# Order of the first norms, transposes and small exponentials in a hybrid decoder layer

## The edit

Six instead of four tiles are normed and transposed ahead of the first step; tiles 6 and 7 follow among steps 1 to 4, where tiles 4 to 7 followed among steps 0 to 4. On ScalarE the two small exponentials (`a_neg`, `esink`, 128x16 each) are moved from step 4 to the start, ahead of all norms, and with them stands the wait for all of the small loads that ScalarE issues (`cst2`, whose last one is `gn`). That wait stood between the first four norms and step 0.

```diff
     def pe_front():
         pe.wait_ge(*at('dve.one', 'const'))
-        for t in range(4):
+        for t in range(6):
             pe_norm('in', t, FR)
         for n in range(NX):
             g, cc = ORDER[n]
             m = n - NP
-            if n == 4:
-                pe_norm('in', 7, FR)
...
             pe_xb(n)
             if n >= 2:
                 pe_xtr(n - 2)
-            if 1 <= n < 4:
-                pe_norm('in', 3 + n, FR)
+            if 2 <= n < 4:
+                pe_norm('in', 4 + n, FR)
...
         for i in range(4):
             act.dma_start(out=hvs[:, i, :], in_=hv[i].partition_broadcast(128)).then_inc(*sig('cst2', by=16))
         act.dma_start(out=gn, in_=gnorm.partition_broadcast(128)).then_inc(*sig('cst2', 'all', by=16))
+        act.wait_ge(*at('cst2', 'all'))
+        act.activation(out=a_neg, in_=hvs[:, 1, :], func=AF.Exp).then_inc(*sig('act.step', 'aexp'))
+        act.activation(out=esink, in_=hvs[:, 3, :], func=AF.Exp).then_inc(*sig('act.step', 'esink'))
         act.wait_ge(*at('dve.one', 'const'))
-        for t in range(5):
-            if t < 4:
+        for t in range(7):
+            if t < 6:
                 act_norm_a('in', t)
             if t >= 1:
                 act_norm_b('in', t - 1)
-        act.wait_ge(*at('cst2', 'all'))
...
             act_xb(n)
-            if n < 4:
-                act_norm_a('in', 4 + n)
-                act_norm_b('in', 4 + n)
+            if 1 <= n < 3:
+                act_norm_a('in', 5 + n)
+                act_norm_b('in', 5 + n)
             if n >= 1:
                 act_xc(n - 1)
...
-            if n == 4:
-                act.activation(out=a_neg, in_=hvs[:, 1, :], func=AF.Exp).then_inc(*sig('act.step', 'aexp'))
-                act.activation(out=esink, in_=hvs[:, 3, :], func=AF.Exp).then_inc(*sig('act.step', 'esink'))
...
         dve.memset(eps_t, EPS).then_inc(*sig('dve.one', 'const'))
-        for t in range(4):
+        for t in range(6):
             dve_rstd('in', t)
             if t >= 1:
                 dve_nT('in', t - 1)
-        dve_nT('in', 3)
+        dve_nT('in', 5)
...
-            if 2 <= n < 5:
-                dve_nT('in', 2 + n)
-            if n == 4:
-                dve_nT('in', 7)
+            if 3 <= n < 5:
+                dve_nT('in', 3 + n)
             if n - 3 in NA:
                 dve_nT('in', NA[n - 3])
             dve_conv(n)
-            if n < 4:
-                dve_rstd('in', 4 + n)
+            if 1 <= n < 3:
+                dve_rstd('in', 5 + n)
```

## What the kernel has to compute

```python
def rmsnorm(x, w):
    xf = x.astype(jnp.float32)
    y = xf * lax.rsqrt(jnp.mean(xf * xf, axis=-1, keepdims=True) + EPS)
    return (y * w.astype(jnp.float32)).astype(x.dtype)

def mixer(h, pos, ssm0, conv0, kbuf, vbuf, lp):      # h = rmsnorm(x, norm_mix)
    proj = h @ lp['w_in']
    z, xbc, dt_raw, q, k, v = jnp.split(proj, [s1, s2, s3, s4, s5], axis=-1)
    xbc, conv_new = causal_conv(xbc, conv0, lp['conv_w'], lp['conv_b'])   # 4 taps, bias, silu
    ...
    a = -jnp.exp(lp['a_log'].astype(jnp.float32)).reshape(SSM_GROUPS, SSM_REP)
    y, ssm_new = ssd_scan(...)
    att = swa_banded(q, k, v, sinks)                 # softmax with exp(sink) in its sum
    out = jnp.concatenate([y, att.reshape(b, T, ATT_WIDTH)], axis=-1) @ lp['w_out']
    return out, ssm_new, conv_new, k_new, v_new

def layer(x, ...):
    x = x + mixer(rmsnorm(x, lp['norm_mix']), ...)
    x = x + cross_attn(rmsnorm(x, lp['norm_x']), mk, mv, lp)
    x = x + ffn(rmsnorm(x, lp['norm_ffn']), lp)
```

## Baseline

| what | value |
|---|---|
| measured, three runs | 2096.56, 2293.64, 2309.94 us (median 2293.64) |
| the profiled execution's own time | 2097.88 us |
| span of its slowest core (core 1) | 2096.8 us |
| spans of the eight cores | 2070.2 to 2096.8 us |
| TensorE (matmul) busy | 1808.1 us, 86% |
| VectorE busy | 830.0 us, 40% |
| ScalarE busy | 612.3 us, 29% |
| GpSimd busy | 319.0 us, 15% |
| first x/B/C step begins on TensorE (core 1) | 44.71 us |

### Profiler output for the unedited kernel

How to read it: one execution, slowest core, us unless ns; L and a number is a source line. 1 busy time by engine, 2 the same in 40 slices (tenths; PEclk the granted TensorE clock), 3 DMA queues, 4 the chain that set the end, 5 groups by cost and what they waited for, 6 DMA issues and landing times.

```text
span 2096.8 us, 33149 instructions; the slowest of 8 cores (2070.2 to 2096.8 us)
## 1 busy us (share of the span) xinstructions
PE 1808.1 (86%) x12380; PEld 1008.8 (48%) x12380; DVE 830.0 (40%) x1481; ACT 612.3 (29%) x918; POOL 319.0 (15%) x538
## 2 busy tenths in 40 slices
PE   2588898889874399895599999999999989999997
PEld 1244453434430144452344486446844764585464
DVE  1466765877756512507511132112301321141127
ACT  3798553555552200722910000000000000000004
POOL 0100113433320000022111001110201022011100
PEclk9799999999895599997899999999999999999999
DMA  9361255000068276559243336441643264145434
GB/s 236 71 141 48 47 82 89 1 1 1 1 99 270 74 150 124 124 86 151 42 70 60 56 51 106 74 73 26 92 80 61 38 105 68 34 62 103 79 81 170
DMA packets 72554, 174.41 MB, mean 83 GB/s; under 512 B 10544, under 2 KB 19504, under 8 KB 68784
## 3 DMA queue, kind: packets, MB, share of 16 engines
q0 software_dynamic: 55616, 111.24, 33.8%
q1 hardware_dynamic: 15776, 60.40, 8.8%
q10 hardware_dynamic: 1008, 0.67, 0.1%
HBM read 264.10 MB, written 21.42 MB: 136 GB/s over the span
## 4 chain that ended last, share of the span: by engine, by line
PE 66%; DMA 9%; DVE 8%; ACT 8%; issue 7%; POOL 1%; DVEq 0%; ACTq 0%; SPq 0%; POOLq 0%
PE ps L471 54%; DMA wu<-w_up 3%; PE ps L616 3%; ACT xn L1012 2%; PE ps L628 2%; DMA h0f<-sssm 2%; DVE cacc L1479 2%; PE ps L987 1%; DMA xine<-xpv 1%; PE ps L643 1%; DMA s_ssm<-h0f 1%; ACT L1015 1%; DMA wblk<-cmk 1%; ACT cacc L1043 1%; DVE rden L1825 1%
## 5 line engine op out<-in xcount | busy, mean ns | idle before, releaser
L471 PE MATMUL ps<-mixT,wg 128*128 128x512 bf16 (+1 forms) x2112 | 351.5, 320 | 14.1 <-DMA wu<-w_up 12.6
L471 PE MATMUL ps<-mixT,wu 128*128 128x512 bf16 (+1 forms) x2112 | 346.0, 317 | 0.0
L1372 ACT ACTIVATE sg<-ps 128x512 f32<-128x512 f32 x132 | 62.4, 473 | 894.7 <-PE ps L471 891.0
L471 PE MATMUL ps<-wd,aT 128*128 128x256 bf16 (+1 forms) x2736 | 306.7, 273 | 4.3 <-DVE aT L1409 3.7
L1409 DVE TENSOR_TENSOR aT<-sg,ps 128x512 bf16<-128x512 f32 x132 | 70.0, 532 | 584.2 <-PE ps L471 583.7
L471 PEld LDWEIGHTS ps<-wd,aT 128*128 128x128 bf16 (+1 forms) x2736 | 265.8, 99 | 44.5 <-issue 17.8
L471 PEld LDWEIGHTS ps<-mixT,wg 128*128 128x128 bf16 x2112 | 162.6, 99 | 185.7 <-issue 23.1
L1409 DVE TENSOR_TENSOR resid<-resid,ps 128x256 f32<-128x256 f32 (+1 forms) x378 | 170.1, 457 | 197.9 <-PE ps L471 193.3
L471 PEld LDWEIGHTS ps<-mixT,wu 128*128 128x128 bf16 x2112 | 161.3, 98 | 166.1
L471 PE MATMUL ps<-wblk,mixT 128*128 128x512 bf16 (+1 forms) x576 | 128.4, 384 | 1.1 <-ACT mixT L1221 1.1
L1479 DVE SCALAR_TENSOR_TENSOR cacc<-cbuf,cw,cacc 128x512 f32<-128x512 f32 x132 | 99.1, 751 | 74.1 <-ACT cacc L1043 64.3
(11 more groups left out here) (294 smaller groups left out, 2021.8 us busy)
## 6 DMA issues: line engine op xcount, KB each, us to landing
wg<-w_gate POOLq DMA_DIRECT2D x88, 256.0 KB, 7.9
wu<-w_up POOLq DMA_DIRECT2D x88, 256.0 KB, 11.4
wd<-w_down POOLq DMA_DIRECT2D x50, 320.0 KB, 5.5
xin<-xo SPq DMA_DIRECT2D x8, 1024.0 KB, 6.1
wblk<-w_out POOLq DMA_DIRECT2D x16, 512.0 KB, 15.3
h0f<-sssm SPq DMA_DIRECT2D x16, 512.0 KB, 6.5
s_ssm<-h0f SPq DMA_DIRECT2D x16, 512.0 KB, 4.6
xin<-xo SPq DMA_DIRECT2D x32, 256.0 KB, 9.2
```

The source lines that it names most:

```text
L471: i = pe.matmul(out, lhsT=lhs[k], rhs=rhs[k], start=(k == 0), stop=(k == n - 1))
L1372: act.activation(out=sg[k % 2][:, 0:gsz], in_=bank(B.of[('fg', n, c2, gi)])[:, 0:gsz], func=AF.Silu).then_inc(*sig('act.sg', n, c2, gi))
```

## Forecast, written ahead of the run

The prediction took the kernel, where the change acts, to be bound by the serial start from x tile to x/B/C steps. It summed 2096.6 + 25 for the later fifth step - 1.7 for exponentials to about 2120 us, range 2102 to 2138.

## Timing with the edit

The kernel now needs 0.98% more time.

| | before | changed |
|---|---|---|
| median of 9 runs each | 2096.56 us | 2114.82 us |
| ratio of undisturbed runs, 95% interval | 1 | 1.0098 [1.0070, 1.0127] |
| span of the slowest core in the profiled execution | 2096.8 us (core 1) | 2107.2 us (core 5) |
| first x/B/C step starts, mean of 8 cores | 45.4 us | 80.1 us |
| fifth step starts, mean of 8 cores | 92.1 us | 113.1 us |

The kernel became about 1% slower, some 20 us. (The first three runs before had a median of 2293.64 us because two of them fell into a slower state of the chip; the ratio leaves such runs out on both sides.)

What follows compares the result with a forecast made beforehand.

Steps and rivals of the forecast that it cites:

- the wait: ScalarE ahead of all norms: waiting for gn until 40.4 us plus 1.7 us of exponentials shifts the first norm 28.2 us.
- the give-back of the new order: Steps one to five: two norms fewer among them give back some 10 us, fifth step at about 117 us.
- The landing of gn: Small loads at the start: gn, issued at 4.2 us, still lands at 40.4 us; no less traffic ahead of it.
- The pace of the norms: Norms ahead of the first step: two xn buffers pace them at about 6.45 us a tile, six ending near 78 us.
- The order alone: Reordered norms without the wait: roughly nothing, since norms moved forward delay the first step by what they later save.
- The 1.7 us of exponentials: Table load of 1.28 us and two exponentials on ScalarE: added ahead of the norms, falling away behind the fifth step.
- Nothing absorbs the delay: Behind the fifth step: its 25 us delay reaches the end, as the front feeds everything and TensorE gates later weight loads.

Runs made afterwards that it cites:

- the short wait: Changed kernel, but the two rows the exponentials read are issued first on their own semaphore, the other small loads awaited after six norms; ratio to the kernel before 0.9994 [0.9980, 1.0008].

## Afterwards

### Why the prediction was right or wrong: the wait held, the give-back of the new order was mis-sized

**The cause.** The kernel became 1% slower because ScalarE, ahead of its first norm, waits for a semaphore that gn's load completes, and that load lands about 41 us after the start, while the first x tile landed at about 14 before. With this wait and the exponentials moved alone, the norms in their old order, the ratio was 1.0086 [1.0062, 1.0110]. With the norms reordered alone it was 0.9983 [0.9972, 0.9995]. With everything in place but the exponentials waiting only for their own two rows (landed by 10.4 us) it was 0.9994 [0.9980, 1.0008]. The whole change measured 1.0098 [1.0070, 1.0127].

**The forecast time.** 2120 us was forecast: 2096.6 us before, plus 25 us for a later fifth step, less 1.7 us for exponentials that leave the steps. 2114.82 us was measured, and by the ratio of 1.0098 the loss is 20.5 us where 23 us were forecast. The interval of the ratio, 0.70 to 1.27%, is 15 to 27 us and holds both, so that the times alone don't show a fault; the traces do.

**The step that failed: the give-back was too small.** The forecast had the first step 35 us later and the fifth 25, since two norms fewer among the steps would give back some 10 us. In the mean of the cores the first step slipped by 34.7 us and the fifth by 21.0, so 13.7 us came back. It is the new order that gives them back: with the norms reordered alone the first step came 10.7 us later and the fifth 2.9 us earlier, 13.6 us in all; with the wait and the exponentials moved alone it was 0.9 us (23.7 and 22.8 us late). The lines of the slowest cores show where. Before:

```profile
44.71 9.70 PE L471 MATMUL ps<-hTp,wxb 128*128 128x512 bf16 x32 [2.12 <-DVE hTp L1409]
...
51.05 0.60 ACT L1040 ACTIVATE cbuf<-ps 128x512 f32<-128x512 f32 x1 [10.59 <-PE ps L471]
...
78.98 2.00 ACT L1021 ACTIVATE xn<-xin,nst 128x2048 bf16<-128x2048 f32 x1 [0.36 <-DVE nst L1415]
```

In the changed kernel:

```profile
83.89 0.60 ACT L1038 ACTIVATE cbuf<-ps 128x512 f32<-128x512 f32 x1 [5.93 <-PE ps L471]
...
100.36 2.00 ACT L1019 ACTIVATE xn<-xin,nst 128x2048 bf16<-128x2048 f32 x1 [0.36 <-DVE nst L1412]
```

From the first step to the fifth it took 47.17 us before (44.71 to 91.88) and takes 32.80 us now (79.87 to 112.67), 14.4 us less. ScalarE's stretch from its copy of the first step to the end of the scaling of tile 7 fell from 29.9 us (51.05 to 80.98, four norms) to 18.5 us (83.89 to 102.36, two norms): 11.5 of the 14.4 us. Another 2.3 us lie ahead of that copy, which came 6.34 us after the first step's start before and 4.02 us after it now, and 0.6 us behind the scaling. The first stretch is TensorE's pace: the first two steps took 9.70 us for 32 matmuls, 0.30 us each, behind a wait of 2.12 us for VectorE; now the first three follow the transposes at once and take 10.83 us for 48, 0.23 us each. The granted clock of these stretches (the columns are explained below; the first two lines are of the kernel before, the last of the changed one):

```profile
44.71:49.50 4.79, 4.79 (x12) 1.71 (x13) 0.00 (x0) 0.00 (x0) 0.00 (x0) 1.00 1.01 273
49.50:54.41 4.91, 4.91 (x22) 1.90 (x20) 1.77 (x3) 3.26 (x5) 0.22 (x2) 1.00 1.04 176
79.87:90.70 10.83, 10.83 (x50) 4.69 (x48) 6.21 (x8) 4.53 (x7) 0.47 (x4) 1.00 0.32 45
```

The slow part before is the first half, with 12 matmuls in 4.79 us, and the granted clock is 1.00 there as well, the level of 2.4 GHz. So these rows don't put the pace down to the clock, and its cause stays open.

**The landing of gn was read rightly.** The argument was that the load is issued at 4.2 us and took 36.2 us, and that the change puts no traffic ahead of it. In the changed kernel it took 36.6 us on the slowest core. Rows of the changed kernel, by stretch (columns: window, length, busy us and instructions of TensorE's matmuls and weight loads, VectorE, ScalarE and GpSimd, granted clock, share of the DMA engines, GB/s):

```profile
10.00:20.00 10.00, 0.00 (x0) 0.00 (x0) 0.00 (x0) 0.00 (x0) 0.00 (x0) 1.00 0.99 239
20.00:30.00 10.00, 0.00 (x0) 0.00 (x0) 0.00 (x0) 0.00 (x0) 0.00 (x0) 1.00 0.73 203
30.00:40.00 10.00, 0.00 (x0) 0.00 (x0) 0.00 (x0) 0.00 (x0) 0.00 (x0) 1.00 0.95 278
```

None of the compute engines is busy from 10 to 40 us, while the DMA engines are 73 to 99% busy with tiles and weights, and gn's bytes are among them. The Trainium skill, page "DMA: Bandwidth & Descriptors", section "Queues, rings and completion order", says that each DMA engine goes round-robin, packet by packet, over the queues that it has work for; a load on a queue of its own would by that rule take its turns among the others. The trace is in keeping with it: four loads of 8 KB each, issued ahead of gn (512 KB) on the same queue, took 12.0 to 31.7 us to land. No run isolates the rule.

**The pace of the norms was read rightly.** 6.45 us a tile was forecast, from scaling, transposes, square and root around two buffers; it took 6.38, and the first step was forecast at 80 us and started at 79.87.

**The order alone was called roughly nothing.** It gained 0.17% (0.05 to 0.28%), as the fifth step came 2.9 us earlier with the norms reordered alone. That the norms moved forward cost what they later save was nearly so: they cost 10.7 us at the first step and saved 13.6.

**The 1.7 us of exponentials.** The forecast put them in front of the norms and took them away behind the fifth step. In front they cost 1.5 us: the root of the first tile comes 4.88 us after gn lands (41.07 to 45.95), where before it came 3.39 us after the tile landed (13.87 to 17.26). Now two tables are loaded on this stretch, that of the exponentials and Sqrt's behind the first square, where before it was Sqrt's alone, ahead of the square. With the short wait this falls into the wait for the tile and costs nothing. Behind the fifth step more fell away than forecast. In the kernel before, ScalarE loads a table for the exponentials and then has to load Silu's again (the first line below is the root of the first tile):

```profile
17.26 0.29 ACT L1015 ACTIVATE nst<-nst,eps_t 128x1 f32<-128x1 f32 x1
...
101.87 1.28 ACT L1148 ACT_TABLE_LOAD   x1
...
106.54 1.28 ACT L1051 ACT_TABLE_LOAD   x1
```

In the mean of the cores ScalarE's copy of the seventh step comes 13.8 us after that of the fifth before, and 14.1 us with the norms reordered alone; in all three kernels with the exponentials in front it is 10.2 us. These 3.6 us are gained on ScalarE, and not all of them reach the end of the steps. With the short wait the kernel was no faster than with the exponentials left at the fifth step, 0.9994 against 0.9983 with overlapping intervals.

The Trainium skill, page "ScalarE: Activation LUTs", section "What ACT_TABLE_LOAD costs", gives 1283 ns for the load and 2.66 us with a drain for every switch. The trace agrees with the load and shows no drain of that length: the sum ends at 44.58 us, the load starts at 44.65 and the root at 45.95, so a switch took 1.37 us.

**"Nothing absorbs the delay" held nearly.** The fifth step was 21.0 us late in the mean of the cores and the last matmul of the x/B/C steps 18.5 us, so 2.5 us were made up between them, where the exponentials left the steps. With the wait and the exponentials moved alone it was 22.8 and 21.8 us, 1.0 us; what makes the difference was not looked into. The whole kernel was late by the ratio's 0.98%, 20.5 us. The single profiled executions differ by less at their slowest cores (2107.2 against 2096.8 us); the repeated runs decide.

### What to carry to other kernels

Ahead of moving a small operation to the front, look up when the semaphore that it needs is completed, not how long the operation takes: two exponentials of 0.2 us brought a wait of 41 us with them, because their operand shares a semaphore with a later, slow load. Give what is needed first a semaphore of its own and issue it first; that alone brought the 1% back here. And take a change of two parts apart: here one part hid a small gain (0.17%) under the loss of the other.

### What was not expected of the hardware

A load of 8 KB, issued at 3.7 us at the latest, took up to 31.7 us to land while tiles and weights kept the DMA engines busy; two of the four, issued first in the run with the short wait, had landed by 10.4 us. And gn's landing differs from core to core in one execution: the wait for it ended between 35.37 and 43.90 us.
